# Twelve rows of adaLN conditioning on TensorE in four column groups

## The chip, the cores and the metric

One core of one Trainium2 chip. The metric is the device time of one execution in microseconds, the median of the runs; lower is better.

## The reference, cut to what matters

One layer of a hybrid backbone: a prompt block of 128 tokens and a latent grid of 512 tokens, model width 1024, all in fp32. Two conditioning vectors, one for the prompt and one for the latents, give six vectors each (shift, scale and gate for the mixer and for the expert stage):

```python
mod = jax.nn.silu(cond) @ w_ada + b_ada          # (1, 1024) @ (1024, 6144), once per vector
sh1, sc1, gt1, sh2, sc2, gt2 = jnp.split(mod, N_MOD, axis=-1)
h = _modulate(_rmsnorm(x, norm1_g), sh1, sc1)
p = h @ w_in
...
x = x + gt1[:, None, :] * y
h2 = _modulate(_rmsnorm(x, norm2_g), sh2, sc2)
x = x + gt2[:, None, :] * _peer(h2, peer_wq, peer_keys, peer_u, peer_v)
```

The mixer is a Hyena long convolution beside a chunked retention; the second half is a product-key expert stage with gathered rows of two 16384-row tables.

## The kernel before, in words

The engines run programs written out by hand, with semaphores between them. The conditioning product is cut into twelve *rows*: row n is 512 columns of `mod`, both conditioning vectors at once, so its result is 2 x 512. Its weight is 1024 x 512 fp32, 2 MB, in SBUF as eight k-tiles of 128 x 512 (`w[:, k, :]`).

`mod_row(n)` (line 1510) computes it in one of two ways. For rows 0 to 3, 10 and 11 TensorE multiplies eight times: a stationary 128 x 2 (`silu_c`, two columns per k) against the moving 128 x 512, summed in two partitions of a PSUM bank. For rows 4 to 9 VectorE does the work in `mod_sums` (line 959): sixteen multiply-adds over the weight leave `modsum`, 128 x 2 x 512, and TensorE only sums its partitions with two products against `pick_row`. `mod_rows` (line 955) copies the finished row to SBUF (`modrow`), `mod_turn` (line 1522) turns it by small transposes into columns, `mod_columns` (line 976) adds the bias.

The order on TensorE, `order` at line 283: rows 0 and 1, two small turns, row 2, the turns of the normalised input (`hT`), row 3, the turn of rows 0 to 3. Then the four projections `pr` of `w_in` (j = 0 to 3, five blocks of 128 tokens, 8 products each). After j = 1 come rows 4 and 5, after j = 2 rows 6 and 7, after j = 3 rows 8 and 9; a small filter MLP follows each of j = 0 to 2. The turn of a pair stands behind the first block of the next projection. Then 40 transposes (`qk`), rows 10 and 11, their turn, and the retention stage, whose products begin at line 1588.

Weights pass through three slots of SBUF. SP issues their loads in the order of `wtiles` (line 460) at line 511; each load waits until its slot has been given back (`used`, line 496), and whatever stands behind it in SP's program waits too. The order from `w_in` of j = 0 on, and the slots:

```python
for what in ("q", 4, "k", 5, "v", 6, 7, "g", 8, 9):
...
for n in range(4, 12):
    slot_of[w_ada[n]] = 2 if n < 11 else 0
for j in range(4):
    slot_of[w_pr[j]] = (1, 0)[j % 2]
for n in range(3):
    slot_of[w_hy[n]] = (1, 0, 2)[n]
```

After 9 come the first Hyena weight (slot 1), `w_ada[10]` (slot 2), `w_ada[11]` (slot 0) and two more Hyena weights. A weight of rows 4 to 9 is given back by VectorE at the end of `mod_sums`; `w_in` by TensorE after the projection.

Of the kernel before, what the change touches and what calls it, by code (L numbers as in the profile page):

```python
# [25 lines left out]
ALU = mybir.AluOpType  # L26
ACT = mybir.ActivationFunctionType
AX = mybir.AxisListType

P = 128  # L30
D = 1024
KD = D // P
# [81 lines left out]
def build_trunk_layer(nc, io):  # L114

    ctx = ExitStack()
    with ctx:
# [12 lines left out]
        DA = sb("DA", [P, 6 * D])  # L130
# [3 lines left out]
        ident = sb("ident", [P, P])  # L134
# [7 lines left out]
        sml = sb("sml", [P, 256])  # L142
# [3 lines left out]
        def seg(area, lo, n, pat=None, **kw):  # L146
            v = area[:, lo:lo + n]
            return v.rearrange(pat, **kw) if pat else v


        silu_c = sml[:, 0:16]
        convc = sml[:, 16:64]
        bfcol = sml[0:64, 64:68]
        decay = sml[:, 68:76]
# [23 lines left out]
        adac = seg(DA, 3200, 64)  # L178
        modc = seg(DA, 3264, 96, "p (c m) -> p c m", c=2)
        modt = DA[0:96, 3360:3360 + P]  # L180
        modrow = [DA[0:2, 3584 + 512 * i:4096 + 512 * i] for i in (0, 1, 2, 3, 0, 1, 0, 1, 0, 1, 0, 1)]
        modsum = [seg(DA, lo, D, "p (c n) -> p c n", c=2) for lo in (2 * D, 4608)]
        pick_row = sml[:, 204:208]
        hbuf = [seg(DA, 0, D), seg(DA, D, D)]
        ropt1 = seg(TA, 2048, 512, "p (h a c) -> p h a c", h=NH, a=2)
        ropt2 = seg(TA, 2560, 512, "p (h a c) -> p h a c", h=NH, a=2)
# [110 lines left out]
        T_COND, T_CONV, T_ADAR, T_MOD1, T_MODT = (ticket[name,] for name in ("cond", "conv", "ada", "mod1", "modT"))  # L297
        T_HT = ticket["hT", 0, 0]

        def t_row(n):  # L300
            return ticket["row", n]
# [105 lines left out]
        bank_freed = [sem(f"bank_freed{i}") for i in range(8)]  # L407

        def free_bank(pe, t):

            if t >= 8:
                pe.wait_ge(bank_freed[t % 8], t // 8)
            return bank[t % 8]

        def filled(eng, t):

            eng.wait_ge(bank_filled[t % 8], t // 8 + 1)
            return bank[t % 8]

        def readout(eng, t):  # L420
# [7 lines left out]
            bias_loaded filt_ready spectrum_ready z_ready mod2_loaded hyg_loaded ssy_ready vary_ready sdy_ready  # L428
            yhy_ready x1_ready ss2_ready var2_ready sd2_ready h2_ready keys_loaded topk_done pair_ready exp_done
            gates_ready mod3_loaded key_filled key_ready hot_ready cell_filled stage_filled pre_filled glu_ready act_ready  # L430
            v_used acc_filled vrow_used urow_used rgelu_ready rwgt_ready mod_sum_ready varf_ready sdf_ready y_ready stored states_stored dve_chain act_chain
            prompt_topk prompt_pairs prompt_exp prompt_gates pu_used pv_used pgelu_ready pwgt_ready pdiag_ready
            psum_ready""".split()
        s = {n: sem(n) for n in names}
# [27 lines left out]
        w_pr, w_ada = {}, {n: n for n in range(4)}  # L462
# [28 lines left out]
        def weight(pe, n):  # L491

            pe.wait_ge(w_full[slot_of[n]], 16 * slot_of[:n + 1].count(slot_of[n]))
            return wslot[slot_of[n]]

        def used(eng, n):

            eng.sem_inc(w_used[slot_of[n]], 1)
# [160 lines left out]
        def _(act):  # L659
            A = nc.scalar  # L660
# [10 lines left out]
                act.wait_ge(s["act_chain"], chain[0])  # L671

            ps = filled(act, T_COND)
            A.activation(silu_c, ps[:, 0:16], ACT.Silu).then_inc(bank_freed[T_COND % 8], 1)
            ps = filled(act, T_CONV)
            copy_out(T_CONV, convc, ps[:, 0:48])
            copy_out(T_ADAR, adac, filled(act, T_ADAR)[:, 0:64])
# [256 lines left out]
        def _(dve):  # L934
# [3 lines left out]
            def link(ins):  # L938

                chain[0] += 1  # L940
                ins.then_inc(s["dve_chain"], 1)
                dve.wait_ge(s["dve_chain"], chain[0])

            def frees(ins, t):
                ins.then_inc(bank_freed[t % 8], 1)

            def inverse_root(ss, var, sd, rs, n, got, said, sd_done, count):

                dve.wait_ge(s[got], count)
                V.tensor_scalar(var, ss, 1.0 / n, EPS, ALU.mult, ALU.add).then_inc(s[said], 1)  # L950
                dve.wait_ge(s[sd_done], count)
                link(V.reciprocal(rs, sd))


            def mod_rows(*tiles):
                for n in tiles:
                    frees(V.tensor_copy(modrow[n], filled(dve, t_row(n))[0:2, :]), t_row(n))

            def mod_sums(n):

                w = weight(dve, w_ada[n])
                if n >= 6:
                    filled(dve, t_row(n - 2))
                acc = modsum[n % 2]
                for k in range(KD):
                    for c in range(2):
                        x = silu_c[:, 8 * c + k:8 * c + k + 1]
                        if k == 0:
                            ins = V.tensor_scalar(acc[:, c, :], w[:, k, :], x, None, ALU.mult)
                        else:  # L970
                            ins = V.scalar_tensor_tensor(acc[:, c, :], w[:, k, :], x, acc[:, c, :], ALU.mult, ALU.add)
                    link(ins)
                used(dve, w_ada[n])
                dve.sem_inc(s["mod_sum_ready"], 1)

            def mod_columns(t, first, n):

# [5 lines left out]
            def gain_columns(first, gain):  # L983

                m = modc[:, :, first:first + 8]
                link(V.scalar_tensor_tensor(m, m, 1.0, adac[:, gain:gain + 8].unsqueeze(1).to_broadcast([P, 2, 8]), ALU.add, ALU.mult))

            inverse_root(ss1, var1, sd1, rs1, D, "ss1_ready", "var1_ready", "sd1_ready", 1)
            mod_rows(0, 1)
            for b in range(NB):  # L990
# [37 lines left out]
            link(V.tensor_tensor(eb, eb, dist[:, 3, :].unsqueeze(1).to_broadcast([P, NH, P]), ALU.mult))  # L1028
            link(V.tensor_tensor(mask[:, :, :], ef, eb, ALU.add))
            V.tensor_scalar(mask[:, :, :], mask[:, :, :], P ** -0.5, None, ALU.mult).then_inc(s["masks_ready"], 1)  # L1030
            link(V.memset(pick_row, 0.0))
            V.memset(pick_row[:, 0:1], 1.0)
            link(V.memset(pick_row[:, 3:4], 1.0))

            dve.wait_ge(s["const_loaded"], 32)
            for j, dst in enumerate((qt, kt)):
                for b in range(1, NB):
                    t = t_pr(j, b)
                    ps = filled(dve, t)[:, :].rearrange("p (h a c) -> p h a c", h=NH, a=2)
                    out = dst[:, b, :].rearrange("p (h a c) -> p h a c", h=NH, a=2)  # L1040
                    cos = rope[:, 0, b - 1, :].unsqueeze(1).to_broadcast([P, NH, 64])
                    sin = rope[:, 1, b - 1, :].unsqueeze(1).to_broadcast([P, NH, 64])
                    for a in range(2):
                        V.tensor_tensor(ropt1[:, :, a, :], ps[:, :, a, :], cos, ALU.mult)
                    V.tensor_tensor(ropt2[:, :, 0, :], ps[:, :, 1, :], sin, ALU.mult)
                    frees(V.tensor_tensor(ropt2[:, :, 1, :], ps[:, :, 0, :], sin, ALU.mult), t)
                    readout(dve, t)
                    V.tensor_tensor(out[:, :, 0, :], ropt1[:, :, 0, :], ropt2[:, :, 0, :], ALU.subtract)
                    V.tensor_tensor(out[:, :, 1, :], ropt1[:, :, 1, :], ropt2[:, :, 1, :], ALU.add).then_inc(s["rope_ready"], 1)
                    dve.wait_ge(s["rope_ready"], 4 * j + b)  # L1050
                if j == 0:
                    mod_sums(4)
                    sine_argument(0)
                    mod_sums(5)
            mod_rows(4, 5)
            mod_sums(6)
            sine_argument(1)
            mod_sums(7)
            mod_columns(t_mod(0), 16, 8)
            mod_rows(6, 7)  # L1060
            sine_argument(2)
            mod_sums(8)
            mod_sums(9)
            mod_columns(t_mod(1), 24, 8)
            mod_rows(8, 9)
            dve.wait_ge(s["retg_loaded"], 16)
# [420 lines left out]
        def _(pe):  # L1487
            MM = nc.tensor.matmul

            def done(ins, t):  # L1490
                ins.then_inc(bank_filled[t % 8], 1)

            def product(out, t, pairs):

                for i, (l, r) in enumerate(pairs):
                    ins = MM(out, l, r, start=(i == 0), stop=(i == len(pairs) - 1))  # L1496
                done(ins, t)
# [12 lines left out]
            def mod_row(n):  # L1510

                t = t_row(n)
                if n not in range(4, 10):
                    w = weight(pe, w_ada[n])
                    product(free_bank(pe, t)[0:2, :], t, [(silu_c[:, k:16:8], w[:, k, :]) for k in range(KD)])
                    filled(pe, t)
                    used(pe, w_ada[n])
                else:
                    pe.wait_ge(s["mod_sum_ready"], n - 3)
                    product(free_bank(pe, t)[0:2, :], t, [(pick_row[:, 2 * c:2 * c + 2], modsum[n % 2][:, c, :]) for c in range(2)])  # L1520

            def mod_turn(t, tiles):
                ps = free_bank(pe, t)
                for i, n in enumerate(tiles):
                    readout(pe, t_row(n))
                    for j in range(4):
                        m = 4 * i + j
                        ins = nc.tensor.transpose(ps[:, 2 * m:2 * m + 2], modrow[n][:, j * P:(j + 1) * P], ident[0:2, 0:2])
                done(ins, t)

            readout(pe, T_COND)
# [7 lines left out]
            for b in range(NB):  # L1539
                pe.wait_ge(s["h_ready"], b + 1)  # L1540
                for j in range(2):
                    turn(T_HT + 2 * b + j, [hbuf[b % 2][:, (4 * j + i) * P:(4 * j + i + 1) * P] for i in range(4)])
            mod_row(3)
            mod_turn(T_MOD1, range(4))
            pe.wait_ge(s["hT_act_ready"], 1)
            pe.wait_ge(s["hT_dve_ready"], 1)
# [345 lines left out]
```

## Time and profile before

| | before |
|---|---|
| median of 3 runs | 2414.05 us (2413.19 to 2414.65) |
| the profiled execution, its own time | 2418.46 us |
| its span, first to last instruction | 2416.5 us |
| mean granted TensorE clock | 0.911 |
| TensorE busy | 2098.1 us, 87% of the span |
| VectorE busy | 1521.1 us, 63% |
| HBM traffic | 656.7 MB, 272 GB/s over the span |

Times in the views are microseconds from the span's start. PE is TensorE (its matmuls), PEld its weight loads, DVE VectorE, ACT ScalarE, POOL GpSimd, SP the engine that issues the weight loads. An idle time in brackets stands with what ended it. One fp32 product is two matmul instructions on TensorE, a transpose is one. [...]

### The profile page before, as it was taken

The page shows a single profiled execution, that of the slowest core. Times are in us where ns is not written, and L with a number is a line of the kernel's source. Part 1 is how long each engine was busy: PE and PEld are TensorE (multiplying, and loading weights), DVE is VectorE, ACT ScalarE, POOL GpSimd, SP SyncE. Part 2 cuts the span into 40 slices and gives each one's busy share as a digit, 9 for nine tenths or more (in the row PEclk, how much of TensorE's full clock was granted, in tenths as well). Part 3 has the DMA queues.
Part 4 walks back from the last instruction along what each step waited for, and adds up shares of the span by engine and source line. Part 5 has one row for each costly group of instructions (what it writes and reads, how often), then busy time and mean ns, then how long its engine had stood idle before and what let it go on. Part 6 is the DMA issues. An engine that isn't in the chain of part 4 may idle for free.

```text
span 2416.5 us, 19753 instructions
## 1 busy us (share of the span) xinstructions
PE 2098.1 (87%) x6734; PEld 1218.4 (50%) x6734; DVE 1521.1 (63%) x3350; ACT 277.6 (11%) x604; POOL 936.9 (39%) x811
## 2 busy tenths in 40 slices
PE   6999898899887998989755556989999999999996
PEld 2433654343373443434354445656666666666663
DVE  1485623332227999999989995656555665565545
ACT  2101212100111111111111110000000000000000
POOL 1000000000000676777436664545555555555531
PEclk9999998999899899999855557999999999999998
DMA  8145311000441899999689889999999999999983
GB/s 283 61 171 181 132 35 70 0 0 3 152 172 45 316 385 337 346 336 340 228 283 332 322 320 327 403 383 408 409 408 395 408 408 408 408 406 400 402 334 136
DMA packets 192754, 658.04 MB, mean 272 GB/s; under 512 B 16143, under 2 KB 32730, under 8 KB 183120
## 3 DMA queue, kind: packets, MB, share of 16 engines
q0 software_dynamic: 114672, 419.73, 46.5%
q1 hardware_dynamic: 77984, 237.06, 25.7%
q8 instruction: 54, 0.88, 0.1%
q14 instruction: 44, 0.36, 0.0%
HBM read 636.76 MB, written 19.97 MB: 272 GB/s over the span
## 4 chain that ended last, share of the span: by engine, by line
PE 55%; DVE 31%; DMA 10%; issue 2%; ACT 2%; SPq 0%; DVEq 0%; ACTq 0%; PEldq 0%
PE bank L1496 22%; PE bank L1830 15%; PE bank L1844 15%; DMA W<-in_peer_ut 8%; DVE RA L1334 4%; DVE RA L1407 3%; DVE HA L1455 3%; DVE TA L1424 2%; DVE W L1334 2%; DMA W<-in_w_ada 2%; DVE HA L1454 2%; DVE TA L1241 1%; DVE TA L1252 1%; DVE DA L1244 1%; PE bank L1735 1%
## 5 line engine op out<-in xcount | busy, mean ns | idle before, releaser
L653 POOL DMA_INDIRECT RA<-in_peer_u,RA x256 | 379.5, 1483 | 432.3 <-DVE sml L1407 377.2
L1830 PE MATMUL bank<-RA,W 128*128 128x256 f32 x2048 | 460.1, 384 | 36.2 <-DMA W<-in_peer_ut 36.2
L1830 PEld LDWEIGHTS bank<-RA,W 128*128 128x128 f32 x2048 | 392.7, 192 | 121.6 <-issue 36.2
L1844 PE MATMUL bank<-W,HA 128*128 128x512 f32 x1024 | 449.6, 592 | 0.0
L1424 DVE SCALAR_TENSOR_TENSOR TA<-RA,row_gates,TA 128x1024 f32<-128x1024 f32 x254 | 327.1, 1288 | 1.7
L1407 DVE CUSTOM_DVE_ANT_0 RA<-RA,HA 128x1024 f32<-128x1024 f32 x256 | 311.9, 1218 | 0.1
L1844 PEld LDWEIGHTS bank<-W,HA 128*128 128x128 f32 x1024 | 194.6, 190 | 218.5 <-issue 215.2
L653 POOL DMA_INDIRECT RA<-in_peer_v,RA x256 | 249.0, 973 | 118.9 <-issue 77.1
L1818 PE MATMUL bank<-HA 128*128 128x128 f32 x512 | 138.5, 452 | 117.0 <-DVE HA L1455 117.0
L1818 PEld LDWEIGHTS bank<-HA 128*128 128x128 f32 x512 | 119.7, 311 | 135.9 <-DVE HA L1455 126.9
L634 POOL DMA_INDIRECT RA<-in_peer_u,RA x86 | 106.6, 1239 | 199.5 <-DVE RA L1288 116.4
L1496 PE MATMUL bank<-W,HA 128*128 128x512 f32 x320 | 141.5, 603 | 5.2 <-ACT HA L699 5.2
L1496 PE MATMUL bank<-RA,DA 128*128 128x512 f32 (+1 forms) x272 | 120.4, 604 | 8.3 <-DVE RA L1175 7.5
L1783 PE MATMUL bank<-RA,W 128*128 128x512 f32 x240 | 123.1, 609 | 3.9 <-PE bank L1763 3.9
L611 POOL DMA_DIRECT2D TA<-in_hy_norm_g x1 | 0.6, 560 | 310.5 <-DVE HA L1197 310.5
L1496 PE MATMUL bank<-HA,W 128*128 128x128 f32 (+1 forms) x384 | 106.7, 437 | 0.0
L1763 PE MATMUL bank<-DA 128*128 128x512 f32 x176 | 87.4, 629 | 18.8 <-DVEq L1349 10.1
L1334 DVE CUSTOM_DVE_ANT_0 RA<-RA,HA 128x1024 f32<-128x1024 f32 x86 | 102.1, 1223 | 2.6 <-DMA RA<-in_peer_u,RA 1.4
L1496 PEld LDWEIGHTS bank<-W,HA 128*128 128x128 f32 x320 | 61.2, 193 | 83.1 <-issue 77.7
L1468 DVE TENSOR_TENSOR HA<-DA 128x512 f32<-128x512 f32 x21 | 14.6, 694 | 136.2 <-PE bank L1844 112.5
L1468 DVE TENSOR_TENSOR HA<-DA,TA 128x512 f32<-128x512 f32 x22 | 15.2, 693 | 134.4 <-PE bank L1844 134.4
L1763 PE MATMUL bank<-W,DA 128*128 128x512 f32 x168 | 82.1, 617 | 12.5 <-DVEq L1349 7.4
(260 smaller groups left out, 2302.0 us busy)
## 6 DMA issues: line engine op xcount, KB each, us to landing
W<-in_peer_ut SPq DMA_DIRECT2D x64, 1024.0 KB, 12.2
W<-in_peer_v SPq DMA_DIRECT2D x64, 1024.0 KB, 9.0
W<-in_w_ada SPq DMA_DIRECT2D x12, 2048.0 KB, 9.3
W<-in_peer_wq SPq DMA_DIRECT2D x8, 2048.0 KB, 10.4
cells<-W SPq DMA_DIRECT2D x8, 2048.0 KB, 9.5
W<-in_w_in SPq DMA_DIRECT2D x7, 2048.0 KB, 12.6
W<-in_w_out SPq DMA_DIRECT2D x4, 2048.0 KB, 8.4
DA<-cells SPq DMA_DIRECT2D x8, 1024.0 KB, 19.7
```

The lines of the kernel that those rows point to most:

```text
L634: g.indirect_dma_start(out=pu[n % PSLOTS], out_offset=None, in_=io["peer_u"], in_offset=bass.IndirectOffsetOnAxis(ap=IDXP[:, n // TOPK, n ...
L653: g.indirect_dma_start(out=rows[n % RSLOTS], out_offset=None, in_=io["peer_u" if what == "dot" else "peer_v"], in_offset=bass.IndirectOffs ...
L1334: V.tensor_tensor_reduce(out=pu[n % PSLOTS], in0=pu[n % PSLOTS], in1=H2[:, 0, :], scale=1.0, scalar=0.0, op0=ALU.mult, op1=ALU.add, accum_ ...
L1407: V.tensor_tensor_reduce(out=urow[n % RSLOTS], in0=urow[n % RSLOTS], in1=H2[:, 1 + n // P, :], scale=1.0, scalar=0.0, op0=ALU.mult, op1=AL ...
L1424: V.scalar_tensor_tensor(acc, v, w, acc, ALU.mult, ALU.add).then_inc(s["vrow_used"], 1)
L1455: V.tensor_scalar(hot2[i], iota[:, :], keyT[1][:, t:t + 1], keyT[2][:, t:t + 1], ALU.is_equal, ALU.mult).then_inc(s["hot_ready"], 1)
L1496: ins = MM(out, l, r, start=(i == 0), stop=(i == len(pairs) - 1))
L1763: ins = MM(ps[:, :], diag[n % DSLOTS], pv[n % PSLOTS][:, j * 512:(j + 1) * 512], start=(k == 0), stop=(k == PSTEP - 1))
L1783: ins = MM(ps[:, :], w[:, k, c], h2T[:, k, 1:NB, :], start=(k == 0), stop=(k == KD - 1))
L1818: MM(bank[4 + g % 4][:, t % 4 * P:(t % 4 + 1) * P], hot2[t % 8], hot1[t % 8], start=True, stop=True).then_inc(s["cell_filled"], 1)
L1830: ins = MM(ps[:, a * ND * P:(a + 1) * ND * P], utile[p % 3][:, a, k, :], h2T[:, k, 1 + NG:NB, :], start=(k == 0), stop=(k == KD - 1))
L1844: ins = MM(bank[2 * b + j][:, :], act_w[p % 2][:, a, b * P:(b + 1) * P], vtile[p % 3][:, a, j * 512:(j + 1) * 512], start=(p == 0 and a == ...
```

## The change

All twelve rows become TensorE products. The stationary side is `silu_pad`, 128 x 8 x 32: two columns of silu values per k-tile, the other 30 zero. Product k writes its 32 partitions of the bank at 32 x (k mod 4), so that k = 0 to 3 begin and k = 4 to 7 end the sums of four column groups; the bank then holds four partial rows for each conditioning vector. The whole bank, 128 partitions, is copied out, and `mod_turn` no longer transposes: it multiplies by `pick_row`, 128 x 2, made from the identity so that it adds the four partial rows while it turns them. VectorE's sums go; slots, load order and the place of every row on TensorE stay.

```diff
-        modrow = [DA[0:2, 3584 + 512 * i:4096 + 512 * i] for i in (0, 1, 2, 3, 0, 1, 0, 1, 0, 1, 0, 1)]
-        modsum = [seg(DA, lo, D, "p (c n) -> p c n", c=2) for lo in (2 * D, 4608)]
-        pick_row = sml[:, 204:208]
+        modrow = [seg(DA, 3584 + 512 * (n % 4), 512) for n in range(12)]
+        silu_pad = seg(DA, 2 * D, 256, "p (k c) -> p k c", k=KD)
+        pick_row = sml[:, 204:206]
...
-            A.activation(silu_c, ps[:, 0:16], ACT.Silu).then_inc(bank_freed[T_COND % 8], 1)
+            act.wait_ge(s["pad_ready"], 1)
+            A.activation(silu_pad[:, :, 0:2], ps[:, 0:16].rearrange("p (c k) -> p k c", c=2), ACT.Silu).then_inc(
+                bank_freed[T_COND % 8], 1)
...
-                    frees(V.tensor_copy(modrow[n], filled(dve, t_row(n))[0:2, :]), t_row(n))
-
-            def mod_sums(n):
...
+                    frees(V.tensor_copy(modrow[n], filled(dve, t_row(n))[:, :]), t_row(n))
...
+            V.memset(silu_pad, 0.0).then_inc(s["pad_ready"], 1)
+            dve.wait_ge(s["c_loaded"], 32)
+            V.tensor_reduce(pick_row, ident[:, :].rearrange("p (g x) -> p x g", g=4)[:, 0:2, :], AX.X, ALU.add).then_inc(
+                s["pad_ready"], 1)
...
                 if j == 0:
-                    mod_sums(4)
                     sine_argument(0)
-                    mod_sums(5)
             mod_rows(4, 5)
-            mod_sums(6)
             sine_argument(1)
-            mod_sums(7)
             mod_columns(t_mod(0), 16, 8)
             mod_rows(6, 7)
             sine_argument(2)
-            mod_sums(8)
-            mod_sums(9)
...
                 t = t_row(n)
-                if n not in range(4, 10):
-                    w = weight(pe, w_ada[n])
-                    product(free_bank(pe, t)[0:2, :], t, [(silu_c[:, k:16:8], w[:, k, :]) for k in range(KD)])
-                    filled(pe, t)
-                    used(pe, w_ada[n])
-                else:
-                    pe.wait_ge(s["mod_sum_ready"], n - 3)
-                    product(free_bank(pe, t)[0:2, :], t, [(pick_row[:, 2 * c:2 * c + 2], modsum[n % 2][:, c, :]) for c in range(2)])
+                w = weight(pe, w_ada[n])
+                ps = free_bank(pe, t)
+                for k in range(KD):
+                    g = slice(32 * (k % 4), 32 * (k % 4) + 32)
+                    ins = MM(ps[g, :], silu_pad[:, k, :], w[:, k, :], start=(k < 4), stop=(k >= 4))
+                done(ins, t)
+                filled(pe, t)
+                used(pe, w_ada[n])
...
-                        ins = nc.tensor.transpose(ps[:, 2 * m:2 * m + 2], modrow[n][:, j * P:(j + 1) * P], ident[0:2, 0:2])
+                        ins = MM(ps[:, 2 * m:2 * m + 2], modrow[n][:, j * P:(j + 1) * P], pick_row, start=True, stop=True)
```

## Rows read from the trace of the kernel before

**Rows 1.** The page, part 4: the chain that ended last, by line.

```profile
PE bank L1496 22%; PE bank L1830 15%; PE bank L1844 15%; DMA W<-in_peer_ut 8%; DVE RA L1334 4%; DVE RA L1407 3%; DVE HA L1455 3%; DVE TA L1424 2%; DVE W L1334 2%; DMA W<-in_w_ada 2%; DVE HA L1454 2%; DVE TA L1241 1%; DVE TA L1252 1%; DVE DA L1244 1%; PE bank L1735 1%
```

**Rows 2.** Chain of waits, first 300 us: start us, length us, what the time went to.

```profile
2.12 23.29 DMA W<-in_w_ada
...
42.84 6.25 PE bank L1504 x40
...
198.32 10.65 DMA W<-in_w_ada
...
220.11 8.00 DMA W<-in_w_ada
...
235.49 7.04 PE bank L1496 x16
```

**Rows 3.** Timeline of TensorE, 0 to 290 us: start, busy, line, operation, count, [idle before].

```profile
25.45 7.03 PE L1496 MATMUL bank<-W,sml 128*2 128x512 f32 x16 [1.27 <-DMA W<-in_w_ada]
...
56.35 1.12 PE L1528 MATMUL bank<-ident,DA 2*128 2x2 f32 x16 [0.30 <-PE bank L1496]
...
62.72 37.17 PE L1496 MATMUL bank<-W,HA 128*128 128x512 f32 x80 [5.25 <-ACT HA L699]
...
101.38 34.60 PE L1496 MATMUL bank<-W,HA 128*128 128x512 f32 x80
136.29 3.59 PE L1496 MATMUL bank<-DA,sml 128*2 128x512 f32 x8 [0.30 <-PE bank L1496]
...
141.03 7.13 PE L1496 MATMUL bank<-W,HA 128*128 128x512 f32 x16
...
189.10 27.73 PE L1496 MATMUL bank<-W,HA 128*128 128x512 f32 x64
217.17 1.88 PE L1496 MATMUL bank<-DA,sml 128*2 128x512 f32 x4 [0.33 <-PE bank L1496]
220.24 1.88 PE L1496 MATMUL bank<-DA,sml 128*2 128x512 f32 x4 [1.19 <-DVEq L974]
...
223.22 4.59 PE L1504 MATMUL bank<-ident,RA 128*128 128x128 f32 x40
```

**Rows 4.** Instructions grouped by line and shape, first 300 us: busy us, mean ns | idle before.

```profile
L971 DVE SCALAR_TENSOR_TENSOR DA<-W,sml,DA 128x512 f32<-128x512 f32 x84 | 59.4, 749 | 1.5
...
L957 DVE COPY DA<-bank 2x512 f32<-2x512 f32 x12 | 8.0, 676 | 31.8 <-PE bank L1496 31.7
...
L969 DVE TENSOR_SCALAR DA<-W,sml 128x512 f32<-128x512 f32 x12 | 5.3, 479 | 13.2 <-DMA W<-in_w_ada 13.2
```

**Rows 5.** Timeline of TensorE's weight loads inside row 0 (same columns as 3).

```profile
16.75 0.13 PEld L1496 LDWEIGHTS bank<-W,sml 128*2 128x2 f32 x1 [0.72 <-issue]
17.60 0.13 PEld L1496 LDWEIGHTS bank<-W,sml 128*2 128x2 f32 x1 [0.72 <-issue]
...
22.30 0.09 PEld L1496 LDWEIGHTS bank<-W,sml 128*2 128x2 f32 x1 [0.34 <-issue]
22.73 0.09 PEld L1496 LDWEIGHTS bank<-W,sml 128*2 128x2 f32 x1 [0.34 <-issue]
```

**Rows 6.** Timeline of SP's DMA issues behind row 4's weight (same columns).

```profile
113.37 0.37 SPq L511 DMA_DIRECT2D W<-in_w_ada  x1
113.78 0.58 SPq L511 DMA_DIRECT2D W<-in_w_in  x1
```

**Rows 7.** Timeline of VectorE: the first sum of row 5.

```profile
121.05 0.88 DVE L969 TENSOR_SCALAR DA<-W,sml 128x512 f32<-128x512 f32 x2 [1.10 <-DMA W<-in_w_ada]
```

**Rows 8.** Windows: us, granted clock, DMA share, GB/s, after the issues of group 6.

```profile
121.00:126.60 5.60, 1.00 0.89 328
126.60:131.00 4.40, 1.00 0.00 0
```

**Rows 9.** Windows of TensorE: us, busy us (instructions), granted clock, DMA share, GB/s.

```profile
42.80:49.00 6.20, 6.16 (x40) 0.72 0.72 276
62.70:68.00 5.30, 5.28 (x7) 0.51 0.10 36
```

More of the change, by code:

```diff
@@ L148, in seg @@
             return v.rearrange(pat, **kw) if pat else v
-        silu_c = sml[:, 0:16]
         convc = sml[:, 16:64]
@@ L430, in build_trunk_layer @@
             gates_ready mod3_loaded key_filled key_ready hot_ready cell_filled stage_filled pre_filled glu_ready act_ready
-            v_used acc_filled vrow_used urow_used rgelu_ready rwgt_ready mod_sum_ready varf_ready sdf_ready y_ready stored states_stored dve_chain act_chain
+            v_used acc_filled vrow_used urow_used rgelu_ready rwgt_ready pad_ready varf_ready sdf_ready y_ready stored states_stored dve_chain act_chain
             prompt_topk prompt_pairs prompt_exp prompt_gates pu_used pv_used pgelu_ready pwgt_ready pdiag_ready
@@ L956, in mod_rows @@
                 for n in tiles:
-                    frees(V.tensor_copy(modrow[n], filled(dve, t_row(n))[0:2, :]), t_row(n))
-            def mod_sums(n):
[L961 to L969, printed above, removed]
-                        else:
[L971 to L974, printed above, removed]
+                    frees(V.tensor_copy(modrow[n], filled(dve, t_row(n))[:, :]), t_row(n))
             def mod_columns(t, first, n):
@@ L1030, in _ @@
             V.tensor_scalar(mask[:, :, :], mask[:, :, :], P ** -0.5, None, ALU.mult).then_inc(s["masks_ready"], 1)
-            link(V.memset(pick_row, 0.0))
-            V.memset(pick_row[:, 0:1], 1.0)
-            link(V.memset(pick_row[:, 3:4], 1.0))
             dve.wait_ge(s["const_loaded"], 32)
@@ L1512, in mod_row @@
                 t = t_row(n)
-                if n not in range(4, 10):
-                    w = weight(pe, w_ada[n])
-                    product(free_bank(pe, t)[0:2, :], t, [(silu_c[:, k:16:8], w[:, k, :]) for k in range(KD)])
-                    filled(pe, t)
-                    used(pe, w_ada[n])
-                else:
-                    pe.wait_ge(s["mod_sum_ready"], n - 3)
-                    product(free_bank(pe, t)[0:2, :], t, [(pick_row[:, 2 * c:2 * c + 2], modsum[n % 2][:, c, :]) for c in range(2)])
+                w = weight(pe, w_ada[n])
[6 more added lines that the diff above has]
+                used(pe, w_ada[n])
             def mod_turn(t, tiles):
@@ L1543, in _ @@
             mod_row(3)
+            pe.wait_ge(s["pad_ready"], 2)
             mod_turn(T_MOD1, range(4))
```

## The prediction

> **What bounds the kernel now.** I read the page's split of the chain first [rows 1]: TensorE's helper line L1496 holds 22% of the span, and one weight, `w_ada`, appears among the DMA waits. The reader is to see that this says which engine, not which stage. So the second view is the chain in order of time over the first 250 us, the only stretch in which the conditioning rows run [rows 2]. It shows four things: the start waits 23.29 us for `w_ada` loads; the turns of `hbuf` start at 42.84; near the end of the stage stand a 10.65 us and an 8.00 us wait for `w_ada`; row 11 is done at 235.49 + 7.04 = 242.53. Everything after that instant (retention, convolution, experts) is not touched by the edit, so I take the change of the time to be the change of that instant, plus one turn behind it.
>
> The third view is TensorE's timeline [rows 3]. From 62.72 to 216.83 (the last row of `pr`, 189.10 + 27.73) it has no wait worth the name. It runs the 20 projection blocks, and a pair of rows such as 4 and 5 costs it 3.59 us, because VectorE has already multiplied and summed the weight. The chain's VectorE leg (the two waits above and the sums between them) looks like 30 us to be won; TensorE's row says otherwise: it was busy until 216.83, and row 9 at 220.24 waited only 1.19 us for VectorE.
>
> **The parts of the change.**
> *VectorE's sums go.* 84 + 12 instructions, 59.4 + 5.3 us [rows 4]. By the reading above they keep TensorE waiting 1.19 us at row 9; the rest lies beside TensorE's projections. The copy of a row out of PSUM grows from 2 to 128 partitions at the same 512 columns; it took 0.68 us [rows 4], I leave it there. The memset and the reduce at the start lie in the first 14 us, when TensorE waits for the first weight: nothing, or about 1 us on ScalarE's SiLU, equally hidden.
>
> *A row on TensorE.* One fp32 product is two instructions, so a row of 8 products is 16, spaced 0.43 us at the full clock and 0.85 at half of it [rows 5]; 7.03 us warm [rows 3]. With four column groups the question is how many of the 16 lie beside each other; no row of the trace has two groups at once. Both bounds: none (7.0 us), or four abreast, 4 x 0.43 + 0.15 = 1.9 us. I take the middle. The two instructions of one product use the same group, so the second has to follow the first; but the first of the next product uses another group and can lie beside it. That is 9 steps instead of 16: 9 x 0.43 + 0.1 = 4.0 us. The weights are now 32 columns instead of 2; 0.09 us loads are hidden behind a 0.43 us step, and I cost them at nothing (if not hidden, 16 x 0.09 = 1.4 us a row).
>
> *Where rows 4 to 9 read their weight.* The diff leaves the slots alone: `w_ada[4]` to `w_ada[10]` share slot 2, and SP issues loads in the written order. Until now VectorE emptied slot 2 well ahead of TensorE. Now TensorE itself does, and it runs rows 4 and 5 back to back. The load of `w_ada[5]` can start only when row 4 is done, and TensorE stands for all of it: issued at 113.37, used at 121.05, so 7.7 us [rows 6, 7], with the next `w_in` load (issued 0.41 us later) beside it. That one, too, waits in SP behind `w_ada[5]` now; both are in 12.9 us after the first issue, when traffic ends (328 GB/s for 5.6 us up to 126.6, then none) [rows 8]. The same holds for 6 and 7 (with `w_in` of the gate behind 7) and for 8 and 9.
>
> *The clock.* [...] After 7.7 us I count 5.3 us at half: 6.2 steps in it, the other 2.8 at 0.43, so the second row of a pair costs 6.5 us instead of 4.0 (below: 4.0, if the clock holds).
>
> *The turning product.* A transpose is one instruction, 16 of them 1.12 us; as an fp32 product it is two, each with a 128-column weight load. Nearest row: 40 transposes with such loads took 4.59 us, 0.115 each [rows 3]. So 8 tiles cost 1.8 instead of 0.6 (+1.2), 16 tiles 3.7 instead of 1.1 (+2.6). All are on TensorE's own path; below zero they can't go, each has more instructions than before.
>
> **The sum.** *Up to the projections:* row 1 still waits for its weight until 25.4 [rows 2]. Row 0 is done by 21, so TensorE has then stood over 4 us: I count half clock, 6.5 us, -0.5 (warm: -3.0). ScalarE's norm and the turns at 42.84 follow it. Row 3 comes after those turns, which run at a mixed clock (0.72, [rows 9]): 4.0 to 6.5, -2.0. The turn: +2.6. Together 0 (from -4 to +4). Projections: unchanged.
> *Rows 4 and 5:* TensorE now goes from 135.98 to 141.03, 5.05 us [rows 3]. After: 0.3 + 4.0, release 0.2, wait 7.7, row 5 6.5, 0.3, the small MLP 1.2: 20.2. That is +15.1, with the turn +16.3. `w_in` is in by then (12.9 against 15.7).
> *Rows 6 and 7:* the same, +16.3.
> *Rows 8 to 11:* now 216.83 to 242.53, 25.7 us. After: 0.3 + 4.0 + 0.2 + 7.7 + 6.5 + 0.3 = 19.0 until `w_ada[10]` is issued; it needs 8.0 [rows 2], under which the copy 0.7, the turn 1.8 and the 40 transposes 4.6 disappear; `w_ada[11]` behind it is in at 12.9, row 11 ends at 17.2. 36.2 in all, +10.5, and +1.2 for the last turn.
> Sum: 0 + 16.3 + 16.3 + 11.7 = **+44 us**. The profiled execution took 2418.46 us around its span of 2416.5, so it would take 2463; it lies 4.4 us above the median of the three runs, and on the median 2414.05 the same 44 give 2458.
>
> **The rivals.**
> *Four abreast (A).* A row costs 1.9 us, 3.5 at half clock. Up to the projections -5; a pair then ends with the `w_in` load (12.9 after the issue) rather than with row 5: 0.3 + 1.9 + 0.2 + 12.9 and 0.8 of half clock, 16.1, so +11.1 and +1.2 for the turn, twice; rows 8 to 11: 13.9 to the issue, the load of the Hyena weight still 1.2 in front, 14.1 to `w_ada[11]`, 2.2: 30.2, +4.5 +1.2. Together +25: 2439. For it: nothing in the trace forbids it. Against it: the two steps of one product on one group. [...]
> *No overlap (C): the change doesn't do what it says.* A row stays at 7.0 us, 9.5 with the restart. Start +2.6 (only the turn); a pair 0.3 + 7.0 + 0.2 + 7.7 + 9.5 + 0.3 + 1.2 = 26.2, +21.1 +1.2, twice; the last four 25.0 + 8.0 + 7.0 + 0.3 + 7.0 = 47.3, +21.6 +1.2. Together +70: 2484. For it: every thin product of the trace is spaced as a full one is [rows 3, 5].
> *Faster (D).* If the second weight of each pair were there when asked for, and four abreast held: start -5, pairs +1.2 each, the last four 0.3 + 1.9 + 0.3 + 1.9 + 0.7 + 1.8 + 4.6 + 0.3 + 1.9 + 0.3 + 1.9 = 15.9 instead of 25.7, turn +1.2: -11, 2403. It decides at the wait: with over 4 us at each of the three it is lost, and with two abreast it is +10 even at no wait. Against it: one slot, and the load after row 4 has 7.7 us to go.
>
> **How the numbers follow.** Two abreast (my case) 0.48, A 0.14, C 0.30, D 0.05, and 0.03 for something within 0.2% of now, about what a measurement of this kernel can tell from no change. Faster 0.05, same 0.03, slower 0.92. My case alone: 36 (the clock holds at all three waits) to 54 (loads of weights not hidden), 2450 to 2468. The range reaches down through A (2439) and up past C (2484): 2438 to 2488; outside lie D, the even case and the tails of A and C.
>
> **What would show it.** Right: before rows 5, 7 and 9 a wait of 7 to 8 us for `w_ada` on TensorE, each issue on SP right after the even row; rows of about 4 us warm; half clock after each wait; `pr` of the third weight starting some 15 us later relative to the second's end; no sums on VectorE. Two abreast is wrong if a row's 16 steps end in 2 us or in 7. The whole is wrong if TensorE doesn't wait before the odd rows, and the turns are wrong if 8 tiles take under 1 us.

## The result and the profile after

The changed kernel takes 2442.96 us (median of 4; 2439.97 to 2449.37) against 2413.62 us for the kernel before on the same chip: a ratio of 1.0125, 95% interval 1.0104 to 1.0145, so 1.2% slower, 29 us. The profiled execution took 2442.54 us around a span of 2440.7. VectorE's busy time fell from 1521.1 to 1457.3 us; of those 64 us TensorE had waited for 1.19, before row 9 [rows 3].

The chain of waits of the changed kernel over the first 300 us (start, length, what the time went to):

```profile
2.12 23.44 DMA W<-in_w_ada
...
39.76 6.90 PE bank L1483 x40
...
59.12 37.33 PE bank L1475 x80
...
135.31 13.17 DMA W<-in_w_in
...
187.28 8.24 DMA W<-in_w_ada
...
241.93 9.11 DMA W<-in_w_ada
...
255.29 12.97 DMA W<-in_w_ada
```

Against [rows 2] the start is the same wait for the second weight, the turns of the input come at 39.76 instead of 42.84 and the projections at 59.12 instead of 62.72. Then, where the chain ran on TensorE without a break until 176, it now falls into a load after each even row: 13.17 us to the `w_in` behind `w_ada[5]`, 8.24 to `w_ada[7]`, 9.11 to `w_ada[9]`, 12.97 to `w_ada[11]`.

The timeline of TensorE (start, busy, line, operation, count, idle before and its releaser) shows what the rows cost:

```profile
25.60 3.64 PE L1496 MATMUL bank<-W,DA 128*32 128x512 f32 x16 [7.48 <-DMA W<-in_w_ada]
...
48.84 5.03 PE L1507 MATMUL bank<-sml,DA 128*128 128x2 f32 x32 [0.33 <-PE bank L1496]
...
132.83 1.92 PE L1496 MATMUL bank<-W,DA 128*32 128x512 f32 x16 [0.30 <-PE bank L1475]
143.19 3.56 PE L1496 MATMUL bank<-W,DA 128*32 128x512 f32 x16 [8.44 <-DMA W<-in_w_ada]
147.09 1.26 PE L1475 MATMUL bank<-hid,TA 64*64 64x128 f32 x4 [0.34 <-PE bank L1496]
148.52 7.13 PE L1475 MATMUL bank<-W,HA 128*128 128x512 f32 x16 [0.17 <-DMA W<-in_w_in]
155.49 1.84 PE L1507 MATMUL bank<-sml,DA 128*128 128x2 f32 x16
...
185.21 1.92 PE L1496 MATMUL bank<-W,DA 128*32 128x512 f32 x16 [0.30 <-PE bank L1475]
195.56 3.64 PE L1496 MATMUL bank<-W,DA 128*32 128x512 f32 x16 [8.43 <-DMA W<-in_w_ada]
199.54 2.36 PE L1475 MATMUL bank<-hid,TA 64*64 64x128 f32 x4 [0.33 <-PE bank L1496]
201.83 8.48 PE L1475 MATMUL bank<-W,HA 128*128 128x512 f32 x16
...
239.86 1.92 PE L1496 MATMUL bank<-W,DA 128*32 128x512 f32 x16 [0.30 <-PE bank L1475]
251.09 3.64 PE L1496 MATMUL bank<-W,DA 128*32 128x512 f32 x16 [9.30 <-DMA W<-in_w_ada]
```

A row of sixteen instructions takes 1.92 us where it took 7.03 [rows 3], and 3.6 after a wait. The pair of rows 4 and 5 with its MLP goes from 132.52 to 148.52, 16.0 us instead of 5.05; it ends with the `w_in` load.

Two windows of TensorE (us, length, busy, granted clock, DMA share, GB/s), the wait before row 7 and row 7 itself, show the wait and the half clock behind it (1 is the full clock):

```profile
187.20:195.50 8.30, 0.00 (x0) 0.72 0.87 305
195.50:199.30 3.80, 3.64 (x16) 0.50 1.05 386
```

And the weight loads of row 4 (timeline, same columns as above), eight at once, then four every 0.43 us, where [rows 5] had one every 0.43:

```profile
132.80 0.19 PEld L1496 LDWEIGHTS bank<-W,DA 128*32 128x32 f32 x8 [1.10 <-issue]
133.26 0.15 PEld L1496 LDWEIGHTS bank<-W,DA 128*32 128x32 f32 x4 [0.27 <-issue]
133.69 0.16 PEld L1496 LDWEIGHTS bank<-W,DA 128*32 128x32 f32 x4 [0.27 <-issue]
```

SP's issues show the order that causes the wait. `w_ada[5]` goes out at 134.90, as row 4 ends, and the `w_in` that [rows 6] had behind it still follows 0.41 us later:

```profile
134.90 0.37 SPq L510 DMA_DIRECT2D W<-in_w_ada  x1
135.31 0.58 SPq L510 DMA_DIRECT2D W<-in_w_in  x1
```

### The profile page after: what moved, and what is told of

It reads as the page before. It is cut to its first block, busy times and chain, and to the rows that moved or that the text cites. A ratio compares the mean times of both kernels' runs of the same rounds, so it can differ in the third digit from the quotient of the medians.

```text
span 2440.7 us, 19886 instructions
## 1 busy us (share of the span) xinstructions
PE 2087.9 (86%) x6854; PEld 1228.4 (50%) x6854; DVE 1457.3 (60%) x3253; ACT 277.9 (11%) x604; POOL 939.5 (38%) x811
## 4 chain that ended last, share of the span: by engine, by line
PE 55%; DVE 29%; DMA 12%; issue 2%; ACT 2%; SPq 0%; DVEq 0%; PEldq 0%; ACTq 0%
PE bank L1475 22%; PE bank L1810 15%; PE bank L1824 14%; DMA W<-in_peer_ut 8%; DVE RA L1313 4%; DVE RA L1386 3%; DVE HA L1434 3%; DVE TA L1403 2%; DMA W<-in_w_ada 2%; DVE W L1313 2%; DVE HA L1433 2%; DVE TA L1220 1%; DVE TA L1231 1%; DVE DA L1223 1%; PE bank L1715 1%
```

## The experiments

My theory after the result: the column groups work four abreast and win a few us; moving rows 4 to 9 to TensorE with one slot for their weights puts the load of every second one on the path. The rivals: the rows and turns themselves cost it; the half clock costs it.

Two times are given for each kernel below. The start of retention (the first product of the line that reads `kz`, on TensorE's timeline) holds the effect of the edits, but it is read from one profile each, and the two profiles of the changed kernel differ there by 3.3 us. The time of a run also holds the end of the expert stage, which no kernel here touches and which scatters: from its first product with `peer_ut` to the end of the span it took 935.2 us in the profile of before, 932.3 in that of the changed kernel, 932.6 and 941.7 in two of the spread kernel.

| kernel | retention starts | median us | ratio to before, 95% |
|---|---|---|---|
| before | 245.2 | 2413.62 to 2418.48 by chip | 1 |
| changed | 274.0 | 2442.96 | 1.0125 [1.0104, 1.0145] |
| changed, again | 270.7 | 2442.66 | 1.0116 [1.0096, 1.0137] |
| one group | 314.7 | 2488.47 | 1.0305 [1.0288, 1.0322] |
| one weight a pair | 242.0 | 2414.74 | 0.999 [0.9978, 1.0003] |
| groups, sums kept | 235.1 | 2408.25 | 0.997 [0.9959, 0.998] |
| rows spread | 237.0 | 2405.99 | 0.9963 [0.9949, 0.9977] |
| rows spread, again | 236.3 | 2405.53 | 0.9952 [0.9938, 0.9966] |
| rows spread, one group | 285.5 | 2453.77 | 1.0156 [1.0137, 1.0175] |
| filled wait | 273.4 | 2442.16 | 1.0106 [1.0089, 1.0123] |
| same group in turn | 271.8 | 2443.28 (one run) | |
| spread, norm first | 225.7 | 2400.26 | 0.9938 [0.9923, 0.9953] |

**One group.** The four groups taken back, all else kept.

```diff
-                    g = slice(32 * (k % 4), 32 * (k % 4) + 32)
-                    ins = MM(ps[g, :], silu_pad[:, k, :], w[:, k, :], start=(k < 4), stop=(k >= 4))
+                    ins = MM(ps[0:32, :], silu_pad[:, k, :], w[:, k, :], start=(k == 0), stop=(k == KD - 1))
```

> The changed kernel with all eight products of a row on one column group (32 partitions; the copy and the turn take those 32 alone). Theory: the four groups run abreast, 1.92 us a row in the changed kernel's trace, and this takes that back: rows of 7.0 us warm, the waits of rows 5, 7 and 9 stay near 8.4 us, and the time goes to about 2484 (my no-overlap case). Rival: the waits for the second weight set the end of each pair whatever the row costs; then it stays within 5 us of 2443.

Its timeline of TensorE, rows 4 and 5:

```profile
137.42 7.03 PE L1495 MATMUL bank<-W,DA 128*32 128x512 f32 x16 [0.30 <-PE bank L1475]
152.68 9.32 PE L1495 MATMUL bank<-W,DA 128*32 128x512 f32 x16 [8.23 <-DMA W<-in_w_ada]
```

7.03 and 9.32 us with the same wait between, 1.0305 of before. The groups run abreast in the changed kernel and are worth 1.8% of the time there; the wait does not shrink when the rows grow. The rival, that the waits set the end of a pair whatever a row costs, falls.

**One weight a pair.** Rows 5, 7 and 9 read the weight of the row before, and the three loads are gone; the values of these rows are therefore not the reference's.

```diff
-        for what in ("q", 4, "k", 5, "v", 6, 7, "g", 8, 9):
+        for what in ("q", 4, "k", "v", 6, "g", 8):
...
+        for n in (5, 7, 9):
+            w_ada[n] = w_ada[n - 1]
...
-                used(pe, w_ada[n])
+                if n not in (4, 6, 8):
+                    used(pe, w_ada[n])
```

> Rows 5, 7 and 9 use the weight of rows 4, 6 and 8 and their own three loads are left out, so these rows' values are not the reference's. Theory: the loss is the load that can't start before the even row is done, with the half clock behind it: a pair with its MLP falls from 16 to 6 us, rows 8 to 11 from 30.7 to about 19.5, together -32 us, about 2411. Rival: the loss lies in the rows and turns on TensorE themselves; then only the three waits' overlap with nothing else goes and the time stays above 2430.

```profile
133.04 3.93 PE L1498 MATMUL bank<-W,DA 128*32 128x512 f32 x32 [0.30 <-PE bank L1477]
137.30 1.26 PE L1477 MATMUL bank<-hid,TA 64*64 64x128 f32 x4 [0.33 <-PE bank L1498]
138.49 7.13 PE L1477 MATMUL bank<-W,HA 128*128 128x512 f32 x16
```

In its timeline both rows stand in one piece of 3.93 us, the next block begins at 138.49 instead of 148.52, and the kernel is level with before (2414.74; 2411 expected). The loss is the second loads with what hangs on them, the half clock behind each wait included; the rows and turns themselves, set against what the groups win, cost nothing in sum.

**Groups, sums kept.** The kernel before with column groups and the turning product for rows 0 to 3, 10 and 11 alone.

```diff
                 if n not in range(4, 10):
...
-                    product(free_bank(pe, t)[0:2, :], t, [(silu_c[:, k:16:8], w[:, k, :]) for k in range(KD)])
+                    ps = free_bank(pe, t)
+                    for k in range(KD):
+                        g = slice(32 * (k % 4), 32 * (k % 4) + 32)
+                        ins = MM(ps[g, :], silu_pad[:, k, :], w[:, k, :], start=(k < 4), stop=(k >= 4))
+                    done(ins, t)
```

> The kernel before with one part of the change: column groups and the turning product for rows 0 to 3, 10 and 11 only; rows 4 to 9 keep VectorE's sums. Theory: the start gains 3.6 us as in the changed kernel, rows 10 and 11 end about 11 us earlier relative to their loads less 1.2 for the turn: about 2404, so the groups gain and the moved rows lose. Rival: VectorE's chain of sums and loads up to row 9 holds the end of the stage and only a few us are won: 2410 to 2414.

Rows 10 and 11 on its timeline:

```profile
222.63 1.92 PE L1528 MATMUL bank<-W,row_gates 128*32 128x512 f32 x16 [0.21 <-DMA W<-in_w_ada]
227.99 3.39 PE L1528 MATMUL bank<-W,row_gates 128*32 128x512 f32 x16 [3.43 <-DMA W<-in_w_ada]
```

Retention starts 10 us earlier than before, and the kernel is 0.3% faster (2408.25; 2404 expected). VectorE's sums still bind a little: row 11 waits 3.43 us for a load that SP could issue only after 214.71, when VectorE had given slot 2 back behind row 9's sums. Half of the change wins these 10 us; the other half, from 235.1 to 274.0 or 270.7, loses 36 to 39.

**Rows spread.** The whole change, with rows 4 to 11 one by one among the projection blocks, the load order to match, `w_ada[11]` in slot 1.

```diff
+        row_at = {(0, 4): [4], (1, 1): [5], (1, 4): [6], (2, 1): [7], (2, 4): [8], (3, 1): [9], (3, 3): [10], (3, 4): [11]}
+        turn_at = {(1, 2): 0, (2, 2): 1, (3, 2): 2}
...
-        for what in ("q", 4, "k", 5, "v", 6, 7, "g", 8, 9):
+        for what in ("q", 4, "k", "v", 5, 6, "g", 7, 8, 11, 9, 10):
...
-                if j >= 1:
-                    mod_row(2 + 2 * j)
-                    mod_row(3 + 2 * j)
+                    for n in row_at.get((j, b), ()):
+                        mod_row(n)
```

> The changed kernel with rows 4 to 11 set one by one among the projection blocks, at least two blocks (13.7 us) apart, and the load order and two slots to match; the whole computation. Theory: every load is then hidden behind projections, TensorE runs without a wait from the first projection on, each row costs 1.9 + 0.3 and each turn 1.8: retention starts about 235 instead of 245 us (before) or 274 (changed), about 2404, faster than both. Rival: the loads collide with something else or the rows cost more inside the projections (drain, clock); then 2415 to 2430.

Rows 4, 5 and 11 on its timeline, with the blocks between:

```profile
97.54 1.92 PE L1502 MATMUL bank<-W,DA 128*32 128x512 f32 x16 [0.30 <-PE bank L1481]
99.79 1.26 PE L1481 MATMUL bank<-TA 33*64 33x128 f32 x4 [0.32 <-PE bank L1502]
100.98 14.00 PE L1481 MATMUL bank<-W,HA 128*128 128x512 f32 x32
114.91 1.92 PE L1502 MATMUL bank<-W,DA 128*32 128x512 f32 x16
...
227.04 1.92 PE L1502 MATMUL bank<-W,DA 128*32 128x512 f32 x16 [0.33 <-PE bank L1481]
```

From row 4 on no row waits for its weight: 2405.99 us, 0.9963, and 0.9952 the second time; faster than before and than the changed kernel by 37 us. The second run's expectation:

> The spread kernel once more, beside the next one on the same chip: about 9 us below the kernel before (0.9963 of it, as measured first).

**Rows spread, one group.** The same order with the groups taken back, by the edit of the first experiment.

> Rows 4 to 11 among the projection blocks, but all products of a row on one column group. Theory: with the waits hidden a row costs what its instructions cost, 7.05 instead of 1.92 us: eight rows +41 us, the start +4.8: about 46 us over the spread kernel with four groups, some 35 us over the kernel before. Rival: the wider rows disappear in slack; then under 20 us over the spread kernel.

```profile
255.63 7.05 PE L1501 MATMUL bank<-W,DA 128*32 128x512 f32 x16
262.83 7.10 PE L1481 MATMUL bank<-W,HA 128*128 128x512 f32 x16
```

2453.77 us, against 2405.53 for the spread kernel with four groups on the same chip: 48 us for the groups where 46 were expected. A row now costs what a block of 128 tokens costs, as the two lines of its timeline show. With all rows on TensorE, neither the order nor the groups win alone.

**Filled wait.** Nine full products of no use ahead of rows 5, 7 and 9 are to keep the clock up; beside it the changed kernel once more.

```diff
-                w = weight(pe, w_ada[n])
                 ps = free_bank(pe, t)
+                if n in (5, 7, 9):
+                    for k in range(9):
+                        MM(ps[:, :], hT[:, k % KD, 0:P], hT[:, k % KD, P:P + 512], start=True, stop=True)
+                w = weight(pe, w_ada[n])
```

> The changed kernel itself, beside the next three on one chip: about 29 us over the kernel before, as measured first (ratio 1.0125).

> The changed kernel with nine full products of no use ahead of rows 5, 7 and 9 (into the row's own bank, overwritten by the row), 7.7 us of work in each wait of 8.4 us. It holds TensorE's clock up and leaves the waits as they are. Theory: the half clock behind the waits is the small part of the loss: rows 5, 7 and 9 fall from 3.6 to 1.9, the first block after row 7 no longer starts at half clock, and the pair of rows 4 and 5 stays bound by the w_in load; about 4 us below the changed kernel. Rival: the clock is the main part, 10 us or more.

```profile
142.14 1.92 PE L1499 MATMUL bank<-W,DA 128*32 128x512 f32 x16 [0.70 <-DMA W<-in_w_ada]
144.40 1.26 PE L1475 MATMUL bank<-hid,TA 64*64 64x128 f32 x4 [0.33 <-PE bank L1499]
147.51 8.73 PE L1475 MATMUL bank<-W,HA 128*128 128x512 f32 x16 [1.85 <-DMA W<-in_w_in]
...
201.79 8.83 PE L1475 MATMUL bank<-W,HA 128*128 128x512 f32 x16 [1.90 <-DMA W<-in_w_in]
...
260.98 1.92 PE L1499 MATMUL bank<-W,DA 128*32 128x512 f32 x16 [2.18 <-DMA W<-in_w_ada]
266.35 3.23 PE L1499 MATMUL bank<-W,DA 128*32 128x512 f32 x16 [3.45 <-DMA W<-in_w_ada]
```

The odd rows of its timeline fall to 1.92, all three at a granted clock of 1.00, and the time stays: 2442.16 against 2442.66. I had expected 4 us. What the rows save is waited for at the next load: 1.85 and 1.90 us at the projections, 2.18 and 3.45 at rows 10 and 11. Behind these waits the half clock comes back: the two blocks ran at a granted clock of 0.53 for their first 3.5 and 3.2 us and took 8.73 and 8.83 us where a block takes 7.13, and row 11 took 3.23 at 0.58. So the filling moved the half clock and did not remove it, and what it costs the changed kernel stays open. It is not off the path there: behind row 7 the first profile runs the small MLP in 2.36 us and the next block in 8.48 with no wait between, the second in 1.26 and 7.13, which is most of the 3.3 us between their starts of retention.

**Same group in turn.** The products in an order in which neighbours share a group.

```diff
-                for k in range(KD):
+                for k in (0, 4, 1, 5, 2, 6, 3, 7):
```

> The changed kernel with the products of a row in the order 0, 4, 1, 5, 2, 6, 3, 7, so that two neighbours share a column group. It asks why the two instructions of one product did not hold back the next group, as I had taken. [...]

Row 4 on its timelines, TensorE's products and then its weight loads:

```profile
132.35 1.95 PE L1496 MATMUL bank<-W,DA 128*32 128x512 f32 x16 [0.30 <-PE bank L1475]
```

```profile
132.32 0.21 PEld L1496 LDWEIGHTS bank<-W,DA 128*32 128x32 f32 x8 [1.10 <-issue]
132.78 0.18 PEld L1496 LDWEIGHTS bank<-W,DA 128*32 128x32 f32 x4 [0.25 <-issue]
```

1.95 us against 1.92: with neighbours on one group a row still takes four steps of 0.43 us, and the order in which its products are written costs 0.03. Had each instruction behind a busy group been held back, only the last of each group's four could have lain beside the next group's first: 13 steps of 0.43, 5.6 us, an estimate from the measured step. Why the order costs so little, no run here shows.

**Spread, norm first.** The changed kernel's chain has ScalarE's squares at 30 us, behind a copy whose turn follows row 1. Here the two small turns come first and row 2 goes behind the turns of the input.

```diff
-        order = [("cond",), ("row", 0), ("row", 1), ("conv",), ("ada",), ("row", 2)]
-        order += [("hT", b, j) for b in range(NB) for j in range(2)] + [("row", 3), ("mod1",)]
+        order = [("cond",), ("conv",), ("ada",), ("row", 0), ("row", 1)]
+        order += [("hT", b, j) for b in range(NB) for j in range(2)] + [("row", 2), ("row", 3), ("mod1",)]
```

> The spread kernel with the two small turns ahead of rows 0 and 1 and row 2 behind the turns of the normalised input. In the changed kernel's chain ScalarE's squares wait behind a copy whose turn TensorE runs only after row 1, at 29 us, though the tokens are there earlier. Theory: the norm then lies under the wait for the second weight, the turns of the input start at about 31 instead of 40 us and the projections about 9 us earlier: 9 us below the spread kernel. Rival: the tokens land later than I think or rows 2 and 3 take the norm's place on the path: 3 us or less.

```profile
30.63 4.98 PE L1487 MATMUL bank<-ident,DA 128*128 128x128 f32 x40 [1.48 <-DVE DA L982]
...
49.68 36.29 PE L1479 MATMUL bank<-W,HA 128*128 128x512 f32 x80 [5.25 <-ACT HA L701]
```

The projections start at 49.68 on its timeline, 9.9 us before the spread kernel's. The medians differ by 5.3 us (2400.26, 2405.53) where 9 were expected, and the two intervals overlap; with the expert stage's scatter the rest stays open. It is the fastest version here, 0.62% under before.

## Why the prediction was right or wrong

**Direction and cause: right.** The wait before rows 5, 7 and 9 is there, 8.4, 8.4 and 9.3 us where I had 7.7, each issue on SP right behind the even row; taking the loads away takes the loss away. The third wait's extra 1.6 us I didn't foresee; it comes again in the second profile of the changed kernel (8.91 us after 8.28 and 8.00), and its cause is open.

**Two abreast: wrong, and with it the size.** The step that failed reads "the second has to follow the first; but the first of the next product uses another group", 9 steps, 4.0 us. What it says of the groups, the runs show: the sixteen instructions on one group went one every 0.43 us, 7.03 in all, and products on four groups lay beside each other, with the weight loads of row 4 eight at once and then four every 0.43. The 9 steps don't follow: a row took 4 steps, 1.92 us. I had let the two instructions of one product hold back everything behind them; neither this time nor that of the run with neighbours on one group (1.95 us) shows such a hold. The loads of 32 columns took 0.11 us each in the run with one group, and its warm rows 7.03 to 7.05 like the 7.03 of [rows 3], so there they cost nothing, as I had it. The measured 29 us lie outside my case (36 to 54) and inside the range, which holds them only because it reached down to rival A, to which I had given 0.14. Rival A, four abreast, had +25, and its terms come close: a pair +11.1, measured +10.95 (rows 4 and 5: 16.0 for 5.05) and +11.9 (6 and 7: 184.90 to 201.83, 16.9); rows 8 to 11 +4.5, measured +5.0 (239.55 to 270.23, 30.7 for 25.7). Four groups of fp32 gave 7.03 / 1.92 = 3.66 here.

**The start:** I had 0 for my case and -5 for A; measured -3.6 (59.12 for 62.72). Row 1 took 3.64 us, as A had it with 3.5 for the half clock; row 7 took the same at 0.50, but the trace has no clock record as early as row 1. The turn of 16 tiles took 5.03, not 3.7: it ran at a granted clock of 0.71, and I had priced it warm. The turns of 8 tiles were priced right where the clock was full: 1.84 us for 1.8.

**The half clock:** 3.6 for 1.9 in an odd row, as A had it. The steps of 0.43 and 0.85 us that I tied to the full and the half clock stand in the changed kernel beside a clock record: the weight loads of row 4 come every 0.43 at a granted clock of 1.00, those of row 7 (at 195.56, 196.42 and 197.27) every 0.85 at 0.50. I had counted 5.3 us at half behind each wait, from the 0.51 over 5.30 us that [rows 9] shows behind the wait of 5.25 in [rows 3]. The changed kernel ran at 0.50 from 139.80 to 146.60, from 191.00 to 204.60 and from 245.70 to 262.60: 3.4 us from the start of row 5, 9.0 from that of row 7, 11.5 from that of row 9. I had it on the path, 2.5 us at each of the three rows. In row 5 it lies beside the `w_in` load, for which the next block waits another 0.17 us. Behind row 7 it is on the path of the first profile (2.36 and 8.48 us). At row 9 it is too: SP issues the loads of `w_ada[10]` and `w_ada[11]` only at that row's end, 254.88. Filling the waits gained 0.5 us on the medians, nothing that can be told from zero, but it brought the half clock back in the blocks and in row 11, so the size of this term stays open.

**Rival D (faster, 2403):** the condition I named for it, the second weight in when asked for, is what the spread kernel sets up, and 2406 came out.

**VectorE's wider copy at no extra cost:** right; the copy of 128 partitions took 0.69 us on average for 0.68.

## What to carry to other kernels

When work moves from an engine that ran ahead to the one that sets the pace, look at what the old engine gave back early: here a weight slot, and with it the start of the next load and of all loads behind it in one queue. A faster instruction sequence can be right and still lose by its place; here the gain was kept with one to three projection blocks of 7.1 us between two of rows 4 to 11 and the loads ordered to match, 2405.99 us against 2442.96 with rows back to back and waits of 8.4 to 9.3 us. And a small stationary side on fp32 did not cost a full product here: 32-column groups made a row 3.7 times shorter, 1.92 us for 7.03.

## What the runs showed that I had not expected

- Four column groups of fp32 products ran fully abreast, 1.92 us for sixteen instructions that took 7.03 on one group, and the order of the products mattered by 0.03 us.
- Filling three waits of over 8 us with useless products changed the time by nothing that can be measured, though each row behind a wait ran 1.7 us shorter: the next loads were then waited for, and the half clock came back behind those waits.
